# Expert results added into one row per token by accumulating scatters, in a two-layer encoder with a hierarchical mixture of experts

## Chip, cores, metric

One NeuronCore of a Trainium2 chip. The metric is the device time of one execution, in microseconds (us); a lower time is better. All tensors are float32.

## What is computed

Two layers of attention and mixture of experts over 512 tokens of width 1024, then a norm. The part that matters here is the mixture: each token goes to one of four groups of eight experts (the largest of four logits) and inside the group to the two experts with the largest logits.

```python
gprob = softmax(glog); gidx = argmax(glog); gw = gprob[gidx]
elog = elog.reshape(T, 4, 8)[gidx]
top_v, top_i = top_k(elog, 2)
top_w = softmax(top_v) * gw
combine = sum(one_hot(gidx * 8 + top_i, 32) * top_w)
a = einsum('cd,edf->cef', t, w_g); u = einsum('cd,edf->cef', t, w_u)
z = silu(a) * u * combine
y = einsum('cef,efd->cd', z, w_d)
x = x + y
```

32 experts, each 1024 -> 2 x 256 -> 1024. Both experts of a token lie in one group.

## The kernel before, in words

Every engine has its own program, written out by hand (`@block.sync`, `tensor`, `scalar`, `vector`, `gpsimd`); the order of work is the order of these programs, and semaphores join them. Each layer has these stages: norm and transpose of x; 24 projection tiles (`QKV`) mixed with the attention steps (`ORDER`); gates and branch products; the output projection (`out_step`), between whose steps x is transposed and the router's logits are made; then the experts; then the sum into x and the next norm (`last_two`).

**Routing.** VectorE finds group and experts of two token tiles at a time (`choose_group`), writes one-hot rows `asg`, and per token and expert a pair `info` = (row of the result, row of the token), each less 2T; the result's row is token + T for a token's second expert. TensorE counts ranks with a triangular matrix, so each token has a place 0 to 63 (`CAP`) with each of its experts (`rankm`).

**Pairs.** Experts are done two at a time, 16 pairs a layer, 64 places each: 128 partitions. For pair n, `choose` (VectorE) writes the selection matrix `sel[n % 2]`, `where(n)` (TensorE, `read_info`) multiplies it with `info`, four small fp32r matmuls into bank 7, and `slots(n)` (VectorE) turns the result into two columns of integer rows. Empty places get row 2T, out of bounds, and are left out. POOL then gathers the rows of `h2_rows` by DMA (`gather`), TensorE transposes them (`rows_in`), VectorE scales them (`turned`), TensorE does the up-projection (`up_pair`), ScalarE silu, VectorE the product z, TensorE `turn_z` and `down_pair`; ScalarE and VectorE copy one half each of the result from banks 4 and 5 to `yb[n % 2]` (`y_half`), and POOL scatters it to `y_rows` (1024 rows: two per token), after the gather of pair n + 4. `y_half(n)` waits for the scatter of pair n - 2 (`ysc`). `where(n + 3)` runs in pair n's turn. Ahead of pair 0, TensorE runs `where(0)`, `where(1)`, `where(2)`, three matmuls without use (`keep_busy`) and `rows_in(0)`.

**Weights.** A pair has 4 MB of gate and up weights (`gu`) and 2 MB of down weights (`dn`), in three buffers. Pairs 0 and 1 are loaded during the gates, pair 2 during the output projection; pair 3's first parts wait for `gu_free`, given by pair 0's up-projection; pair p waits for pair p - 3. All weight loads, and the loads of the attention's weight tiles (`load_tile`), the half swaps for the rotation (`swap_halves`) and of the results (`yld`) are in SyncE's queue in one written order; gathers and scatters are in POOL's.

**Weights of the tokens.** After the routing counts VectorE computes two weights per token, `wts` columns 6 and 7. They are applied at the end: for each token tile x += yld[first] * w6, x += yld[second] * w7 (lines 1527 and 1532), out of eight loads of 512 KB (line 465).

**Overflow.** If an expert has more than 64 tokens, further rounds run through all pairs (`overflow`, `more_experts`). The counts of these inputs cause none: the trace has 18 loads of whole `gu` pairs, nine per layer, as the first round alone issues.

Lines: 1374 `info`; 1410 `choose`; 1420 `slots`; 757 `read_info`; 501 `keep_busy`; 763 `turn`; 768 `up_step`; 784 `down_step`; 1427 `turned`; 1470 to 1478 the token weights; 1485 z; 1433 and 1087 `y_half`; 1594 gather; 1599 scatter; 363 and 368 loads in parts; 711 the router's logits; 1145 the start of a reciprocal root with a Newton step (`rstd`).

Of the kernel before, what the change touches and what calls it, by code (L numbers as in the profile page):

```python
# [6 lines left out]
FP32 = mybir.dt.float32  # L7
# [8 lines left out]
P = 128  # L16
T = 512
# [99 lines left out]
def hybrid_encoder(nc, x_in, stream, gu_w, dn_w, params, g_rows, consts, masks, out):  # L117
    L = stream.shape[0]
    y_rows = nc.dram_tensor("y_rows", (2 * T, D), FP32, kind="Internal").ap()
# [25 lines left out]
    info = at("info", o, [TT, NE, 2], F32R); o = after(o + 4 * TT * 2 * NE)  # L145
    info_p = at("info_p", o, [TT, 2, 2], F32R); o = after(o + 4 * TT * 4)
    slot = at("slot", o, [PAIRS, 2], I32); o = after(o + 8 * PAIRS)
# [30 lines left out]
    yld = at("yld", R_Q, [2, TT, D], FP32)  # L178
# [43 lines left out]
    idxf = word(2 * 3, 2, 3)  # L222
# [14 lines left out]
    ms_a, ss_a = small[:, 68:72], small[:, 72:76]  # L237
    ge = small[:, 80:96].rearrange("p (t n) -> p t n", n=NGRP)

    ctx = ExitStack()  # L240
    with ctx:
# [49 lines left out]
        yl_ld = [sems(*(f"yl_ld{k}_{t}" for t in range(TT))) for k in range(2)]  # L291
# [45 lines left out]
        def _(sp):  # L337
# [56 lines left out]
            for l in range(L):  # L394
                for i in range(NT):
                    if 4 <= i < NQ + 4:
                        swap_halves(l, i - 4)
                    if i >= 2 or l == 0:
                        load_tile(l, i)
                    if i == NQ + 3:  # L400

                        need(sp, pv_ok, (l + 1) * STEPS)
                    if NQ + 3 <= i < NQ + 3 + 12:
                        load_piece(l, 0, i - NQ - 3)
# [58 lines left out]
                for t in range(TT):  # L463
                    for k in range(2):
                        sp.dma_start(yld[:, k, t, :], y_rows[k * T + t * P:k * T + (t + 1) * P, :]).then_inc(yl_ld[k][t], 16)
            for t in range(TT):
                sp.wait_ge(fin_ok, t + 1)
                sp.dma_start(out[t * P:(t + 1) * P, :], yld[:, 1, t, :]).then_inc(out_st, 16)
# [10 lines left out]
        def _(pe):  # L479
# [25 lines left out]
            for l in range(L):  # L505
# [248 lines left out]
                def read_info(s, src, e0, done):  # L754

                    for t in range(TT):
                        last = mm(bank[7][:, 0:4], sel[:, s, t, :], src[:, t, e0:e0 + 2, :].rearrange("p e n -> p (e n)"),
                                  start=t == 0, stop=t == TT - 1)
                    last.then_inc(done, 1)
# [87 lines left out]
                where(1)  # L847
                where(2)
# [13 lines left out]
                def more_experts(r, p, q):  # L862
# [3 lines left out]
                    read_info(0, info_p, 0, ov_inf)  # L866
# [15 lines left out]
        def _(act):  # L882
# [49 lines left out]
            for l in range(L):  # L932
# [150 lines left out]
                def y_half(n):  # L1083
# [3 lines left out]
                    run(yb[n % 2][:, 0:T], bank[4][:, :], ACT.Copy).then_inc(ya_ok, 1)  # L1087
# [24 lines left out]
        def _(dve):  # L1112
# [12 lines left out]
            ts(info[:, :, :, 1], c(C_TOK, TT).rearrange("p (t o) -> p t o", o=1).to_broadcast([P, TT, NE]), 0.0, None, ALU.add)  # L1125
# [57 lines left out]
            for l in range(L):  # L1183
# [88 lines left out]

                tt(wr, wr, g2_col.rearrange("p (k o) -> p k o", o=1).to_broadcast([P, KD, NLOG]), ALU.mult)
# [59 lines left out]
                def choose_group(g, l=l):  # L1333
# [15 lines left out]
                    v.tensor_copy(idxf[:, :, 0:1], idx_g[:, :, 0:1].bitcast(U32))  # L1349
                    v.drain()  # L1350
                    tt(other, rows(c(C_IOTA, NGRP)).to_broadcast([P, 2, NGRP]), idxf[:, :, 0:1].to_broadcast([P, 2, NGRP]), ALU.not_equal)
# [15 lines left out]
                    v.tensor_copy(idxf[:, :, 1:3], idx_e[:, :, 0:2].bitcast(U32))  # L1367
                    v.drain()
                    for k in range(2):
                        tt(oh12[:, :, k, :], rows(c(C_IOTA, NE)).to_broadcast([P, 2, NE]),  # L1370
                           idxf[:, :, 1 + k:2 + k].to_broadcast([P, 2, NE]), ALU.is_equal)
                    v.drain()
                    tt(asg[:, two, :], oh12[:, :, 0, :], oh12[:, :, 1, :], ALU.add).then_inc(rk_ok, 1)
                    stt(info[:, two, :, 0], oh12[:, :, 1, :], float(T),
                        c(C_TOK + 2 * g, 2).rearrange("p (t o) -> p t o", o=1).to_broadcast([P, 2, NE]), ALU.mult, ALU.add)
# [40 lines left out]
                def slots(n, done):  # L1416

                    for e in range(2):
                        half = slice(e * CAP, (e + 1) * CAP)
                        last = ts(slot[half, n, :], bank[7][half, 2 * e:2 * e + 2], float(2 * T), None, ALU.add)  # L1420
                    last.then_inc(done, 1)
# [47 lines left out]
                dve.wait_ge(ra_ok, 2 * l + 2)  # L1469
                v.tensor_reduce(wts[:, :, 0], ge, AX.X, ALU.add)  # L1470
                ts(wts[:, :, 4:5], wts[:, :, 3:4], 1.0, None, ALU.add)
                v.drain()
                v.reciprocal(wts[:, :, 1:2], wts[:, :, 0:1])
                v.reciprocal(wts[:, :, 5:6], wts[:, :, 4:5])
                v.drain()
                tt(wts[:, :, 6:7], wts[:, :, 1:2], wts[:, :, 5:6], ALU.mult)
                v.drain()
                tt(wts[:, :, 7:8], wts[:, :, 6:7], wts[:, :, 3:4], ALU.mult)
                dve.wait_ge(xgt_ok, n0 + 1)
                turned(0, xtd_ok)  # L1480
                for n in range(PAIRS):
# [7 lines left out]
                    if n + 3 < PAIRS:  # L1489
                        dve.wait_ge(inf_ok, n0 + n + 4)  # L1490
                        slots(n + 3, ix_ok)
                    y_half(n)

                def more_experts(r, p, q):
# [7 lines left out]
                    v.tensor_copy(info_p[:, :, :, :], info[:, :, bass.ds(2 * p, 2), :].bitcast(FP32))  # L1502
# [222 lines left out]
```

## Time and profile before

| | |
|---|---|
| median of 3 runs | 1395.46 us (1393.19 to 1397.24) |
| the profiled execution | 1392.05 us, its span in the trace 1390.1 us |
| TensorE busy | 1234.4 us, 89% |
| VectorE, ScalarE, POOL busy | 42%, 29%, 17% |
| DMA moved | 306.60 MB |
| mean granted TensorE clock | 0.957 of 2.4 GHz |

Times in rows are us from the span's start. "A <- B" reads "A written from B"; what stands in brackets is how long the engine was idle before, and what ended it. Buffer numbers are left out of names: bank 0 to 7 are all "bank", `raw0` and `raw1` are "raw". Busy time of a stage says little by itself; which wait ends last there says what a change is worth. The engine names are PE (TensorE; PEld is its weight load), DVE (VectorE), ACT (ScalarE), POOL (GpSimd) and SP (SyncE), and a q behind a name is its queue of instructions that issue DMAs.

### The profile page before, as it was taken

Reading aid. Unit: us, or ns where it says so; the run is one execution under the profiler, and the core shown is the slowest. Engines: PE = TensorE matmul, PEld = TensorE weight load, DVE = VectorE, ACT = ScalarE, POOL = GpSimd, SP = SyncE. Lnnn points to the kernel's source line nnn. Section 1 sums busy time; section 2 is a strip of 40 time slices with the busy share of each in tenths; the row PEclk is TensorE's granted clock in tenths of the full one; section 3 lists DMA queues with packets and bytes.
Section 4 is the critical chain, followed back from the end, with each engine's and each line's share of the span. In section 5 each row is a group of like instructions: output and inputs, shape, how many; then the busy total and the mean of one; then the engine's idle time right before and its main releaser. Section 6 shows DMA issues by size and latency. Waiting matters only on the chain.

```text
span 1390.1 us, 17251 instructions
## 1 busy us (share of the span) xinstructions
PE 1234.4 (89%) x6360; PEld 807.0 (58%) x6360; DVE 589.2 (42%) x1349; ACT 406.3 (29%) x754; POOL 238.1 (17%) x182
## 2 busy tenths in 40 slices
PE   6999987999998998889589999889999999988970
PEld 4877756788876433333167777667888743433320
DVE  4467687323334222111265777753232342221115
ACT  5333435333342101000243443443332411100002
POOL 0314130122201111111002232302221011111100
PEclk9999999999999999889899999999999989998995
DMA  4423230363475999999634233105537479999985
GB/s 188 129 81 102 76 92 1 122 212 121 139 273 170 360 425 425 424 422 407 251 125 117 83 88 96 54 16 197 181 106 275 164 252 408 422 424 424 419 351 203
DMA packets 69261, 306.60 MB, mean 221 GB/s; under 512 B 11952, under 2 KB 11952, under 8 KB 58944
## 3 DMA queue, kind: packets, MB, share of 16 engines
q1 hardware_dynamic: 58048, 281.57, 53.9%
q0 software_dynamic: 10992, 23.25, 4.5%
q8 instruction: 48, 0.79, 0.2%
q10 hardware_dynamic: 144, 0.76, 0.2%
q14 instruction: 29, 0.24, 0.1%
HBM read 290.33 MB, written 23.07 MB: 225 GB/s over the span
## 4 chain that ended last, share of the span: by engine, by line
PE 63%; DMA 13%; SPq 8%; DVE 7%; ACT 4%; issue 3%; DVEq 2%; POOL 0%; POOLq 0%; ACTq 0%
PE bank L485 13%; PE bank L487 12%; PE bank L486 12%; PE bank L768 9%; DMA gu<-in_gu_w 9%; SPq L363 5%; PE bank L784 4%; SPq L368 3%; PE bank L625 2%; DMA raw<-in_stream 2%; DVEq L1230 1%; PE bank L763 1%; PE bank L557 1%; ACT prob L976 1%; DVE prob L1253 1%
## 5 line engine op out<-in xcount | busy, mean ns | idle before, releaser
L768 PE MATMUL bank<-gu,xgt 128*64 128x512 f32 x1024 | 240.4, 619 | 43.3 <-DMA gu<-in_gu_w 41.4
L485 PE MATMUL bank<-h_hi,w_hi 128*128 128x512 f32 x640 | 253.8, 397 | 6.4 <-DVE h_lo L1190 3.4
L487 PE MATMUL bank<-h_hi,w_lo 128*128 128x512 f32 x640 | 249.4, 390 | 0.0
L486 PE MATMUL bank<-h_lo,w_hi 128*128 128x512 f32 x640 | 249.3, 389 | 0.0
L768 PEld LDWEIGHTS bank<-gu,xgt 128*64 128x64 f32 x1024 | 75.3, 142 | 204.3 <-issue 151.3
L1134 DVE TENSOR_TENSOR w_lo<-raw,w_hi 128x1024 fp32r<-128x1024 f32 x102 | 127.3, 1248 | 147.9 <-ACT w_hi L894 145.9
L485 PEld LDWEIGHTS bank<-h_hi,w_hi 128*128 128x128 f32 x640 | 120.5, 188 | 32.1 <-issue 5.0
L487 PEld LDWEIGHTS bank<-h_hi,w_lo 128*128 128x128 f32 x640 | 120.2, 188 | 25.8
L486 PEld LDWEIGHTS bank<-h_lo,w_hi 128*128 128x128 f32 x640 | 120.6, 188 | 23.6
L894 ACT ACTIVATE w_hi<-raw 128x1024 fp32r<-128x1024 f32 x102 | 107.5, 1055 | 60.4 <-PE bank L487 59.4
L784 PE MATMUL bank<-dn,zt 128*64 128x512 f32 x512 | 116.9, 598 | 6.3 <-ACT zt L1093 2.8
L1485 DVE TENSOR_TENSOR z<-bank,sil 128x256 f32<-128x256 f32 x32 | 13.6, 425 | 232.5 <-ACT sil L1091 232.5
L1564 POOL TENSOR_TENSOR swp<-swp,cst 128x512 f32<-128x512 f32 x34 | 47.8, 1406 | 288.1 <-DMA swp<-pj 288.1
L1091 ACT ACTIVATE sil<-bank 128x256 f32<-128x256 f32 x32 | 12.3, 384 | 267.0 <-PE bank L768 267.0
L1594 POOL DMA_INDIRECT xg<-h_rows,slot x32 | 32.4, 1012 | 329.4 <-DVE slot L1420 300.8
L1579 POOL TENSOR_TENSOR mab<-mab 128x512 f32<-128x512 f32 x16 | 35.2, 2199 | 267.1 <-DVE mab L1303 267.1
L976 ACT ACTIVATE prob<-prob,small 128x256 f32<-128x256 f32 (+2 forms) x96 | 64.7, 675 | 49.1 <-DVE small L1235 49.1
L1433 DVE COPY yb<-bank 128x512 f32<-128x512 f32 x32 | 22.1, 692 | 116.8 <-PE bank L784 63.7
L784 PEld LDWEIGHTS bank<-dn,zt 128*64 128x64 f32 x512 | 33.9, 136 | 64.7 <-issue 53.7
L1253 DVE TENSOR_SCALAR prob<-prob,small 128x256 f32<-128x256 f32 (+2 forms) x96 | 65.3, 722 | 4.3 <-issue 0.7
L1087 ACT ACTIVATE yb<-bank 128x512 f32<-128x512 f32 x32 | 19.1, 597 | 137.5 <-PE bank L784 75.1
L485 PE MATMUL bank<-w_hi,m_hi 128*128 128x512 f32 x128 | 52.4, 410 | 5.2 <-DVE w_lo L1159 5.2
(169 smaller groups left out, 1634.3 us busy)
## 6 DMA issues: line engine op xcount, KB each, us to landing
gu<-in_gu_w SPq DMA_DIRECT2D x18, 4096.0 KB, 33.1
raw<-in_stream SPq DMA_DIRECT2D x112, 512.0 KB, 3.6
dn<-in_dn_w SPq DMA_DIRECT2D x18, 2048.0 KB, 34.0
gu<-in_gu_w SPq DMA_DIRECT2D x32, 1024.0 KB, 14.2
dn<-in_dn_w SPq DMA_DIRECT2D x20, 1024.0 KB, 19.4
gu<-in_gu_w SPq DMA_DIRECT2D x32, 512.0 KB, 5.5
swp<-pj SPq DMA_DIRECT2D x136, 64.0 KB, 2.6
dn<-in_dn_w SPq DMA_DIRECT2D x16, 512.0 KB, 5.7
```

The source lines that it names most:

```text
L363: sp.dma_start(gu[p % RING][:, :, q * w:(q + 1) * w, :].rearrange("p e k n -> p e (k n)"), gu_w[bass.ds(l * PAIRS + p, 1), :, :, q * w * 2 ...
L368: sp.dma_start(dn[p % RING][:, :, f, :], dn_w[bass.ds(l * PAIRS + p, 1), :, :, f * D:(f + 1) * D].rearrange("o e p n -> p (o e) n")).then_ ...
L485: mm(dst, ah, bh, start=start, stop=False)
L486: mm(dst, ah, bl, start=False, stop=False)
L487: return mm(dst, al, bh, start=False, stop=stop)
L768: last = mm(bank[b][e * CAP:(e + 1) * CAP, :], xgt[:, x_s, k, e * CAP:(e + 1) * CAP], gu[w_s][:, e, k, :], start=k == 0, stop=k == KD - 1)
L784: last = mm(bank[4 + half][e * CAP:(e + 1) * CAP, :], zt[:, f, e * CAP:(e + 1) * CAP], dn[w_s][:, e, f, half * T:(half + 1) * T], start=f ...
L894: run(w_hi[i % 2][:, :], raw[:, i % 2, :], ACT.Copy).then_inc(hi_ok, 1)
L976: last = run(p, p, ACT.Exp, bias=nmx[:, 2 * s + h:2 * s + h + 1], scale=-1.0, accum_out=rsum[:, 2 * s + h:2 * s + h + 1])
L1134: tt(w_lo[i % 2][:, :], raw[:, i % 2, :], w_hi[i % 2][:, :].bitcast(FP32), ALU.subtract).then_inc(lo_ok, 1)
L1253: last = ts(p, p, den[:, 2 * s + h:2 * s + h + 1], None, ALU.mult)
L1564: g.tensor_tensor(swp[:, r % 2, :], swp[:, r % 2, :], c(C_SIN, T), ALU.mult).then_inc(sn_ok, 1)
```

## The change

Scatters add into `y_sum`, one row per token, in place of writing into one of two rows. Each result is multiplied by its token's weight when it leaves PSUM. So that no scatter holds a token twice, the experts are laid out anew: position n holds expert 8 (n mod 4) + n div 4, and a pair holds experts of two groups. `y_sum` is set to zero early in each layer by eight stores. The token weights are computed earlier, ahead of the choice for pair 2, spread to a table per token and expert (`wexp`), and read into each pair's places by four further matmuls (fp32, not fp32r) in `where`. For pairs 0 and 1, whose places are read before the table exists, these matmuls follow `where(1)`.

```diff
-    y_rows = nc.dram_tensor("y_rows", (2 * T, D), ...)
+    y_sum = nc.dram_tensor("y_sum", (T, D), ...)
@@ SyncE
+                    if i == 6:
+                        sp.wait_ge(zr_ok, l + 1)
+                        for t in range(TT):
+                            for half in range(2):
+                                sp.dma_start(y_sum[t * P:(t + 1) * P, half * T:(half + 1) * T], zeros[:, :]).then_inc(zr_st, 16)
                     if i == NQ + 3:
                         need(sp, pv_ok, (l + 1) * STEPS)
+                        sp.wait_ge(zr_st, (l + 1) * 2 * TT * 16)
...
                 for t in range(TT):
-                    for k in range(2):
-                        sp.dma_start(yld[:, k, t, :], y_rows[k * T + t * P:k * T + (t + 1) * P, :]).then_inc(yl_ld[k][t], 16)
+                    sp.dma_start(yld[:, t, :], y_sum[t * P:(t + 1) * P, :]).then_inc(yl_ld[t], 16)
@@ TensorE
-                def read_info(s, src, e0, done):
+                def read_rows(s, alone):
                     for t in range(TT):
-                        last = mm(bank[7][:, 0:4], sel[:, s, t, :], src[:, t, e0:e0 + 2, :].rearrange("p e n -> p (e n)"), ...)
+                        last = mm(bank[7][:, 0:4], sel[:, s, t, :], info[:, t, :], start=t == 0, stop=alone and t == TT - 1)
+                def read_weights(s, src, e0, c0, first=False, last_one=True):
+                    for t in range(TT):
+                        last = mm(bank[7][:, c0:c0 + 2], sel[:, s, t, :].bitcast(FP32), src[:, t, e0:e0 + 2], ...)
...
                     if n:
                         pe.wait_ge(ix_ok, n0 + n)
-                    read_info(n % 2, info, 2 * n, inf_ok)
+                    if n > 2:
+                        pe.wait_ge(sw_ok, n0 + n)
+                    last = read_rows(n % 2, n < 2)
+                    if n >= 2:
+                        last = read_weights(n % 2, wexp, 2 * n, 4)
+                    last.then_inc(inf_ok, 1)
...
                 where(0)
                 where(1)
+                pe.wait_ge(wexp_ok, l + 1)
+                read_weights(0, wexp, 0, 4, first=True, last_one=False)
+                read_weights(1, wexp, 2, 6).then_inc(inw_ok, 1)
                 where(2)
                 keep_busy(bank[6][:, :], 3)
                 rows_in(0)
@@ ScalarE, y_half
-                    run(yb[n % 2][:, 0:T], bank[4][:, :], ACT.Copy).then_inc(ya_ok, 1)
+                    act.wait_ge(sw_ok, n0 + n + 1)
+                    run(yb[n % 2][:, 0:T], bank[4][:, :], ACT.Identity, scale=slotw[:, n:n + 1]).then_inc(ya_ok, 1)
@@ VectorE
+                v.memset(zeros[:, :], 0.0).then_inc(zr_ok, 1)
...
-                        by_group = elg[:, j, 0:NE].rearrange("p (g e) -> p g e", e=EPG)
+                        by_group = elg[:, j, 0:NE].rearrange("p (e g) -> p g e", g=NGRP)
...
-                    stt(info[:, two, :, 0], oh12[:, :, 1, :], float(T), c(C_TOK + 2 * g, 2)..., ALU.mult, ALU.add)
...
                 def slots(n, done):
+                    ts(slot[:, n, :], bank[7][:, 0:1], float(2 * T), None, ALU.add).then_inc(done, 1)
+                def slot_weights(n, c0):
                     for e in range(2):
                         half = slice(e * CAP, (e + 1) * CAP)
-                        last = ts(slot[half, n, :], bank[7][half, 2 * e:2 * e + 2], float(2 * T), None, ALU.add)
+                        last = v.tensor_copy(slotw[half, n:n + 1], bank[7][half, c0 + e:c0 + e + 1])
...
-                    v.tensor_copy(yb[n % 2][:, T:D], bank[5][:, :]).then_inc(yd_ok, 1)
+                    ts(yb[n % 2][:, T:D], bank[5][:, :], slotw[:, n:n + 1], None, ALU.mult).then_inc(yd_ok, 1)
...
                 choose(1, 2, sel_ok)
-                for n in range(3):
+                for n in range(2):
                     dve.wait_ge(inf_ok, n0 + n + 1)
                     slots(n, ix_ok)
-                    if n == 0:
-                        choose(0, 2 * 2, sel_ok)
+                dve.wait_ge(ra_ok, 2 * l + 2)
...
+                for t in range(TT):
+                    for k, dst in enumerate((wexp, wexp2)):
+                        stt(dst[:, t, :], c(C_IOTA, NE), idxf[:, t, 1 + k:2 + k], wts[:, t, 6 + k:7 + k].to_broadcast([P, NE]),
+                            ALU.is_equal, ALU.mult)
+                v.drain()
+                tt(wexp[:, :, :], wexp[:, :, :], wexp2[:, :, :], ALU.add).then_inc(wexp_ok, 1)
+                dve.wait_ge(inw_ok, l + 1)
+                for n in range(2):
+                    slot_weights(n, 4 + 2 * n).then_inc(sw_ok, 1)
+                choose(0, 2 * 2, sel_ok)
+                dve.wait_ge(inf_ok, n0 + 3)
+                slots(2, ix_ok)
+                slot_weights(2, 4).then_inc(sw_ok, 1)
...
-                    dve.wait_ge(yl_ld[0][t], (l + 1) * 16)
-                    stt(x[:, t, :], yld[:, 0, t, :], wts[:, t, 6:7], x[:, t, :], ALU.mult, ALU.add)
+                    dve.wait_ge(yl_ld[t], (l + 1) * 16)
+                    tt(x[:, t, :], x[:, t, :], yld[:, t, :], ALU.add).then_inc(x_ok, 1)
                     if t:
                         mean(t - 1, n + t - 1)
-                    v.drain()
-                    dve.wait_ge(yl_ld[1][t], (l + 1) * 16)
-                    stt(x[:, t, :], yld[:, 1, t, :], wts[:, t, 7:8], x[:, t, :], ALU.mult, ALU.add).then_inc(x_ok, 1)
@@ POOL
-                    pool.indirect_dma_start(out=y_rows[:, :], ..., bounds_check=2 * T - 1, oob_is_err=False)
+                    pool.indirect_dma_start(out=y_sum[:, :], ..., bounds_check=T - 1, oob_is_err=False, compute_op=ALU.add)
+                pool.wait_ge(zr_st, (l + 1) * 2 * TT * 16)
@@ host
+    across = [EPG * (n % NGRP) + n // NGRP for n in range(NE)]
```

Behind `dve.wait_ge(ra_ok, 2 * l + 2)` stand the token weights' operations (1470 to 1478), moved there unchanged from behind the routing counts. Weights, router columns and biases are laid out by `across`; the overflow rounds change in the same way.

## Rows read from the trace of the kernel before

**Rows 1.** The page's GB/s, one number per slice of 34.8 us.
```profile
GB/s 188 129 81 102 76 92 1 122 212 121 139 273 170 360 425 425 424 422 407 251 125 117 83 88 96 54 16 197 181 106 275 164 252 408 422 424 424 419 351 203
```

**Rows 2.** Windows: stretch, length, PE, PEld, DVE, ACT, POOL busy, PEclk, DMA share, GB/s.
```profile
454.00:486.00 32.00, 31.74 (x164) 13.26 (x160) 7.93 (x23) 3.39 (x8) 2.98 (x3) 1.00 0.97 360
486.00:546.00 60.00, 59.34 (x297) 23.01 (x296) 16.09 (x49) 6.16 (x14) 10.11 (x10) 1.00 1.01 424
```

**Rows 3.** The chain that ended last: start us, us, what; both layers.
```profile
546.22 42.30 DMA gu<-in_gu_w
...
1225.78 40.09 DMA gu<-in_gu_w
```

**Rows 4.** Timeline, 513 to 535 us: start us, us, engine, line, operation.
```profile
513.80 1.00 POOL L1599 DMA_INDIRECT y_rows<-yb,slot  x1 [0.31 <-issue]
...
526.17 1.01 POOL L1599 DMA_INDIRECT y_rows<-yb,slot  x1 [0.30 <-issue]
...
534.27 0.42 DVE L1485 TENSOR_TENSOR z<-bank,sil 128x256 f32<-128x256 f32 x1 [5.79 <-ACT sil L1091]
```

**Rows 5.** Timeline around the start of pair 0, layer 0.
```profile
443.16 0.90 DVE L1410 TENSOR_TENSOR sel<-cst,small 128x128 fp32r<-128x128 f32 x4
444.09 0.33 DVE L1420 TENSOR_SCALAR slot<-bank 64x2 int32<-64x2 f32 x2
...
444.56 0.98 PE L757 MATMUL bank<-info,sel 128*128 128x4 f32 x4 [0.60 <-DVE slot L1420]
...
445.41 5.31 PE L501 MATMUL bank<-cst 128*128 128x512 f32 x6
...
447.36 0.15 DVE L1470 TENSOR_REDUCE small<-small 128x4 f32<-128x16 f32 x1
...
448.22 0.17 DVE L1478 TENSOR_TENSOR small<-small 128x4 f32<-128x4 f32 x1
...
452.47 7.09 PE L768 MATMUL bank<-gu,xgt 128*64 128x512 f32 x32 [0.88 <-DVE xgt L1427]
...
454.44 5.52 SPq L363 DMA_DIRECT2D gu<-in_gu_w  x4
```

**Rows 6.** Windows, one microsecond before keep-busy; columns as in rows 2.
```profile
444.00:445.00 1.00, 0.43 (x3) 0.47 (x3) 0.37 (x3) 0.00 (x0) 0.83 (x1) 0.50 0.00 0
```

**Rows 7.** Timeline, small operations and keep-busy matmuls at full clock.
```profile
432.92 0.97 PE L711 MATMUL bank<-par,xtr 128*128 128x36 f32 x8
...
436.13 2.82 PE L501 MATMUL bank<-cst 128*128 128x512 f32 x6
...
438.16 0.29 DVE L1355 SCALAR_TENSOR_TENSOR rt<-rt 128x32 f32<-128x32 f32 x2
```

**Rows 8.** Landing of gathers, 436 to 456 us, and of scatters, 452 to 690 us.
```profile
DMA to landing us min/median/max: 3.6/4.1/4.1
...
DMA to landing us min/median/max: 3.2/9.9/16.7
```

**Rows 9.** The page's software DMA queue: packets, MB, share of 16 engines.
```profile
q0 software_dynamic: 10992, 23.25, 4.5%
```

**Rows 10.** Timeline of layer 0's tail, and its eight loads' landing.
```profile
683.72 0.98 POOL L1599 DMA_INDIRECT y_rows<-yb,slot  x1 [15.53 <-DVE yb L1433]
...
686.95 4.76 SPq L465 DMA_DIRECT2D yld<-y_rows  x8
...
690.67 1.28 DVE L1527 SCALAR_TENSOR_TENSOR x<-yld,small,x 128x1024 f32<-128x1024 f32 x1 [2.53 <-DMA yld<-y_rows]
...
702.77 0.16 DVE L1145 RECIPROCAL small<-small 128x1 f32<-128x1 f32 x1
...
DMA to landing us min/median/max: 3.7/7.2/9.9
```

**Rows 11.** Attention of layer 0: one window, and ScalarE's copy of tile 5.
```profile
44.00:54.00 10.00, 10.00 (x45) 8.27 (x45) 5.39 (x4) 2.89 (x4) 3.99 (x4) 1.00 0.44 119
...
60.11 0.60 ACT L963 ACTIVATE pj<-bank 128x512 f32<-128x512 f32 x1 [3.89 <-PE bank L487]
```

More of the change, by code:

```diff
@@ L144, in hybrid_encoder @@
     nsink = at("nsink", o, [8], FP32); o = after(o + 32)
-    info = at("info", o, [TT, NE, 2], F32R); o = after(o + 4 * TT * 2 * NE)
-    info_p = at("info_p", o, [TT, 2, 2], F32R); o = after(o + 4 * TT * 4)
-    slot = at("slot", o, [PAIRS, 2], I32); o = after(o + 8 * PAIRS)
+    info = at("info", o, [TT, 4], F32R); o = after(o + 4 * TT * 4)
+    wexp = at("wexp", o, [TT, NE], FP32); o = after(o + 4 * TT * NE)
+    wexp2 = at("wexp2", o, [TT, NE], FP32); o = after(o + 4 * TT * NE)
+    wexp_p = at("wexp_p", o, [TT, 2], FP32); o = after(o + 4 * TT * 2)
+    slot = at("slot", o, [PAIRS, 1], I32); o = after(o + 4 * PAIRS)
     small = at("small", o, [288], FP32); o = after(o + 4 * 288)
@@ L177, in hybrid_encoder @@
     g_row = at("g_row", R_Q + 40 * KB, [D], FP32)
[L178 removed]
+    yld = at("yld", R_Q, [TT, D], FP32)
+    fin = at("fin", R_Q + 16 * KB, [TT, D], FP32)
+    zeros = at("zeros", R_W + 46 * KB, [T], FP32)
     raw = at("raw", R_S, [2, 1024], FP32)
@@ L237, in hybrid_encoder @@
     ms_a, ss_a = small[:, 68:72], small[:, 72:76]
+    idxf = small[:, 116:128].rearrange("p (t n) -> p t n", n=3)
+    slotw = small[:, 96:96 + PAIRS + 1]
     ge = small[:, 80:96].rearrange("p (t n) -> p t n", n=NGRP)
@@ L290, in hybrid_encoder @@
             "gu_ok", "sil_ok", "z_ok", "zt_ok", "zte_ok", "dn_ok", "ya_ok", "yd_ok")
-        yl_ld = [sems(*(f"yl_ld{k}_{t}" for t in range(TT))) for k in range(2)]
+        yl_ld = sems(*(f"yl_ld{t}" for t in range(TT)))
+        zr_ok, zr_st, wexp_ok, inw_ok, sw_ok = sems("zr_ok", "zr_st", "wexp_ok", "inw_ok", "sw_ok")
         fin_ok, out_st = sems("fin_ok", "out_st")
@@ L751, in _ @@
                 last.then_inc(cnt_ok, 1)
-                def read_info(s, src, e0, done):
+                def read_rows(s, alone):
                     for t in range(TT):
-                        last = mm(bank[7][:, 0:4], sel[:, s, t, :], src[:, t, e0:e0 + 2, :].rearrange("p e n -> p (e n)"),
-                                  start=t == 0, stop=t == TT - 1)
-                    last.then_inc(done, 1)
+                        last = mm(bank[7][:, 0:4], sel[:, s, t, :], info[:, t, :], start=t == 0, stop=alone and t == TT - 1)
+                    return last
+                def read_weights(s, src, e0, c0, first=False, last_one=True):
+                    for t in range(TT):
+                        last = mm(bank[7][:, c0:c0 + 2], sel[:, s, t, :].bitcast(FP32), src[:, t, e0:e0 + 2],
+                                  start=first and t == 0, stop=last_one and t == TT - 1)
+                    return last
                 def turn(s, done):
@@ L1124, in _ @@
             v.memset(rounds_f[:, :], 0.0)
-            ts(info[:, :, :, 1], c(C_TOK, TT).rearrange("p (t o) -> p t o", o=1).to_broadcast([P, TT, NE]), 0.0, None, ALU.add)
+            ts(info[:, :, :], c(C_TOK, TT).rearrange("p (t o) -> p t o", o=1).to_broadcast([P, TT, 4]), 0.0, None, ALU.add)
             for s in (lo_ok, mx_ok):
@@ L1348, in choose_group @@
                     v.drain()
-                    v.tensor_copy(idxf[:, :, 0:1], idx_g[:, :, 0:1].bitcast(U32))
+                    v.tensor_copy(idxf[:, two, 0:1], idx_g[:, :, 0:1].bitcast(U32))
                     v.drain()
-                    tt(other, rows(c(C_IOTA, NGRP)).to_broadcast([P, 2, NGRP]), idxf[:, :, 0:1].to_broadcast([P, 2, NGRP]), ALU.not_equal)
+                    tt(other, rows(c(C_IOTA, NGRP)).to_broadcast([P, 2, NGRP]), idxf[:, two, 0:1].to_broadcast([P, 2, NGRP]), ALU.not_equal)
                     v.drain()
                     for j in range(2):
-                        by_group = elg[:, j, 0:NE].rearrange("p (g e) -> p g e", e=EPG)
+                        by_group = elg[:, j, 0:NE].rearrange("p (e g) -> p g e", g=NGRP)
                         stt(by_group, other[:, j, :].rearrange("p (g o) -> p g o", o=1).to_broadcast([P, NGRP, EPG]), -3.0e38, by_group,
@@ L1366, in choose_group @@
                     v.drain()
-                    v.tensor_copy(idxf[:, :, 1:3], idx_e[:, :, 0:2].bitcast(U32))
+                    v.tensor_copy(idxf[:, two, 1:3], idx_e[:, :, 0:2].bitcast(U32))
                     v.drain()
@@ L1370, in choose_group @@
                         tt(oh12[:, :, k, :], rows(c(C_IOTA, NE)).to_broadcast([P, 2, NE]),
-                           idxf[:, :, 1 + k:2 + k].to_broadcast([P, 2, NE]), ALU.is_equal)
+                           idxf[:, two, 1 + k:2 + k].to_broadcast([P, 2, NE]), ALU.is_equal)
                     v.drain()
                     tt(asg[:, two, :], oh12[:, :, 0, :], oh12[:, :, 1, :], ALU.add).then_inc(rk_ok, 1)
-                    stt(info[:, two, :, 0], oh12[:, :, 1, :], float(T),
-                        c(C_TOK + 2 * g, 2).rearrange("p (t o) -> p t o", o=1).to_broadcast([P, 2, NE]), ALU.mult, ALU.add)
                     v.drain()
@@ L1491, in _ @@
                         slots(n + 3, ix_ok)
+                        slot_weights(n + 3, 4).then_inc(sw_ok, 1)
                     y_half(n)
```

54 lines of the change are left out of this document (28 added, 26 removed).

## The prediction

> **What bounds the kernel now.** I read the GB/s by slice first [rows 1]: in each of the two layers there are about six slices of 34.8 us in which the DMA engines move some 424 GB/s. The table by stage [rows 2] puts the first six in the expert part and shows the engines' share at 1.01 there, that is, full. The chain that ended last [rows 3] says who waits there: TensorE runs ahead over the first eight pairs, one in 12.38 us (two scatters, 513.80 and 526.17, in [rows 4]), and then stands 42.3 us (40.1 in the second layer) on a weight transfer. A pair's weights are 6.29 MB, 14.8 us at 424 GB/s. So the expert part is as long as its bytes, counted from the moment when the first buffer comes free; TensorE, VectorE and ScalarE have 2.4 us per pair to spare. Three places can move the end: the start of pair 0, the work of the DMA engines inside the part, and the tail from the last pair to the next norm.
>
> **Start of pair 0.** Loads of pair 3 are issued only when the first multiplication of pair 0 frees its buffer: up-projection at 452.47, load at 454.44 (`gu_free`) [rows 5]; between the last loads of pair 2 and this one the engines have moments with nothing to do, as 444 to 445 [rows 6]. What delays pair 0 delays all later loads. Before, the second pair's slots are written at 444.09, `where(2)` runs at 444.56 and the three keep-busy matmuls at 445.41. The change puts between them, in layer 0:
> - the weight chain, moved up from 447.36: to 448.39, 1.03 us [rows 5];
> - eight one-hot products of 128x32: two take 0.29 us and one about 0.16 [rows 7], so 0.16 + 7 x 0.13 = 1.1 us; the sum of 128x128, a quarter of the 0.90 us of a choice [rows 5], and a drain, 0.3 us. `wexp_ok` at about 446.6;
> - TensorE, eight small fp32 matmuls, then VectorE, four copies of 64 rows, then the choice for pair 2 (which must now wait, as it overwrites selection buffer 0), then `where(2)` with eight matmuls instead of four. The granted clock is 0.50 here, the 1.2 GHz level, after TensorE had little to do [rows 6], and four selection matmuls take 0.98 us: 2.0 + 0.64 (two slot writes are 0.32) + 0.90 + 2.0, and three hand-overs of 0.14: 6.0 us.
> Keep-busy then starts near 452.5, 7 us later, and pair 0 follows 7.06 us behind it as now. The gathers cover nothing of this: they land 3.6 to 4.1 us after issue [rows 8], before today's keep-busy ends. The second layer has the same order of work. **+7.0 us per layer, +14.0.** At full clock eight fp32 matmuls take 0.97 us [rows 7], which gives 5.0 per layer as the lower end; 8.5, if an fp32 matmul costs half as much again as the fp32r one, is the upper.
>
> **Inside the pairs.** `where(n)` gains four small fp32 matmuls, 0.5 us: 12.9 us against 14.8, so hidden from the fourth pair on. If that cover went (a faster DMA), it would cost 0.5 us a pair. In the first 32 us the rate is 360 GB/s, so DMA still waits for TensorE there: I charge 0.5 us per layer (0 to 1.5), **+1.0**. VectorE's second slot write goes, two copies come, +0.15 us; its multiply and ScalarE's scaled copy replace copies of the same size, in idle time. The new wait for `sw_ok` stands before ScalarE's eviction and before `where(n+1)`, both behind work that ends microseconds later. The removed `info` products (0.22 us, four times) ran beside TensorE's counting: 0. Gathers read the same rows.
>
> **The scatters.** 512 tokens x 2 experts x 4 KB are 4.19 MB per layer; 15 of 16 scatters are issued before the last weights land, 3.93 MB. An add must fetch the old row first. No row shows an accumulating DMA. Lower end: 0, the fetch hides behind the engines' other queue. Upper end: two more passes, 18.5 us per layer. The nearest row is the software queue's own [rows 9]: 23.25 MB for 4.5% of the engines' span, 372 GB/s while it works, so its bytes occupy the engines nearly as the weights do. I take one more pass at the stage's rate, 3.93 / 0.424 = 9.3 us per layer, **+18.5**. The Trainium skill, Collectives: The Full Stack, section The bandwidth ceiling, puts a reducing transfer at 32.35 GB/s against 62.28 for a copying one, because it reads two sources; by that ratio (1.93) the term would be 17.2, an estimate, and the sum 1.3 us lower. No run here shows that ratio.
>
> **Tail.** The last scatter lands 3.2 us after its issue at 683.72 with idle engines [rows 8, 10]. With a fetch: +1.0 us, between 0 and a doubling, 3.2; two layers **+2.0**. Then SyncE issues eight loads in 4.76 us [rows 10], which land 3.7 to 9.9 us after issue, over 690.7 to about 701 [rows 10], one each 1.5 us. Now four land at 690.7, 692.2, 693.7 and 695.2; one addition each, taken at 1.28 us, replaces two operations of 1.28 us (the first at 690.67). The third ends at 695.0, the joint reciprocal step (small operations as in the weight chain of [rows 5], 1.0 us) follows ScalarE's root and ends at 696.4, the fourth addition at 697.7, and the next such step starts at 698.4 instead of 702.77 [rows 10]. **-4.4 us per layer, -8.8**; not the full 5.1 us of removed VectorE work, because the loads and ScalarE's squares are late next.
>
> **Zeroing.** VectorE's memset of 128x512 is under 0.7 us beside a TensorE that is busy 10.00 of 10.00 us [rows 11]. Eight stores of 256 KB stand in SyncE's queue behind load 6 and ahead of the swap of tile 3 and load 7: 4.8 us of issue by the eight loads of [rows 10], 2.1 MB or 4.9 us of transfer. The swap's first user is the copy of tile 5 at 60.11 [rows 11], two tiles on; load 7's comes later still. Taken as 0, at most 2 us per layer. POOL's wait for the stores ends long before.
>
> **Sum:** 14.0 + 1.0 + 18.5 + 2.0 - 8.8 = +26.7 on the profiled execution's own 1392.05 us: 1418.8. The median of the three runs is 3.4 us above that execution, which would give 1422; I take 1420.
>
> **Rivals.**
> 1. The fetch is free. Only start, pairs and tail stay: 14.0 + 1.0 - 8.8 = +6.2, 1398 to 1402. For it: two queues share the engines, and a scatter's landing has room [rows 8]. Against: the engines' share is 1.01 over 486 to 546 us [rows 2], which leaves no idle time for a read.
> 2. Scatters take the pace. Pair m+2's eviction waits for scatter m; that holds VectorE, then z of pair m+3. From [rows 4, 8]: scatter at 513.80, z at 534.27 (two further pairs on), so a landing may take three pair periods less 18.3 us: 18.8 us now, 26 at 14.8 us per pair. Landings are 9.9 us in the median, 16.7 the longest. It decides above 26 us; at 34 a pair takes 17.4 us, 2.0 more than 14.8 and its 0.62 of scatter, over 12 pairs and two layers: 1420 + 48 = 1468. The same family holds two passes in place of one: 1420 + 18.5 = 1438. Against: a scatter alone lands in 3.2 us, so most of its 9.9 us is waiting behind weights, and this does not double. The Trainium skill, DMA: Bandwidth & Descriptors, section SWDGE vs HWDGE vs iDMA, says an engine changes between queues only at packet boundaries; by that rule the wait stays as it is. The trace agrees as far as 3.2 against 9.9 us goes.
> 3. Faster. The start chain costs little: TensorE, fed twice more before keep-busy, stays at 2.4 GHz, where those three matmuls take 2.8 instead of 5.3 us [rows 5, 7]; the small matmuls fall by 2, so the delay is 2.5 us. With a free fetch and pairs: 2 x (2.5 - 4.4) = -3.8, and -5 where the tail gives its full 5.1: 1387 to 1391. It decides below a delay of about 2.3 us per layer, and only with a free fetch. Against: TensorE idles more ahead of keep-busy, not less.
> 4. The change does not do what it says, if pairing across groups altered the counts and brought an extra round (6.3 MB per pair, +240 us). Counts per expert do not depend on pairing: nil.
>
> **Chances.** Forecast (one pass, give or take a third) 0.55; fetch free or nearly 0.20; pace or two passes 0.18; faster 0.07. This kernel can be told from no change beyond about 0.3%, 4.2 us, so a third of the free-fetch case and a part of the third rival's count as the same. Faster 0.06, same 0.10, slower 0.84. The range runs from the free fetch with its start delay (1400) to two passes with the larger ends of start and last scatter (1438 + 7): 1445.
>
> **What would show it.** Up-projection of pair 0 at about 459.5 instead of 452.47, and keep-busy at 452.5; right or wrong to 1 us. Software queue share 4.5% to about 6%; the last pair's up-projection 16 us later than now in layer 0, of which 7 by the start. Scatter landings near 10 to 20 us, and no TensorE wait on VectorE's z. The next norm's step 4.4 us closer to the last scatter's landing. Wrong would be: pair 0 before 456, a DMA part of unchanged length, or TensorE waiting on evictions.

## The result: slower by 2.7%

The changed kernel takes 1431.6 us (median of 4 runs, 1428.8 to 1433.4), the kernel before 1394.3 in the same comparison: ratio 1.0268, 95% interval 1.0234 to 1.0302. The profiled execution took 1429.98 us with a span of 1428.1, 38.0 more than before. The comparisons below go by ratio, because each group of runs has its own runs of the kernel before; a difference in ratio times 1393 us gives microseconds. The change costs +37.3.

The page's DMA queues, and its rows of the scatters and of the two evictions (busy us, then the mean of one in ns):

```profile
q1 hardware_dynamic: 59200, 281.57, 52.9%
q0 software_dynamic: 10992, 23.26, 6.0%
...
L1463 DVE TENSOR_SCALAR yb<-bank,small 128x512 f32<-128x512 f32 x32 | 24.0, 751 | 114.8 <-PE bank L801 85.6
...
L1641 POOL DMA_INDIRECT y_sum<-yb,slot x32 | 50.6, 1582 | 96.5 <-DVE yb L1463 89.1
L1114 ACT ACTIVATE yb<-bank,small 128x512 f32<-128x512 f32 x32 | 22.0, 687 | 147.3 <-PE bank L801 109.5
```

Packets and megabytes of the software queue are those of [rows 9], but its share of the engines went from 4.5% of 1390.1 us to 6.0% of 1428.1, from 62.6 to 85.7 us: the fetches do not count as bytes and do occupy the engines, 23.1 us for 8.39 MB. (The shares are given to 0.1%, so the 23.1 is good to about 1 us.)

The start of pair 0 in layer 0 (timeline, as [rows 5]):

```profile
443.37 0.16 DVE L1444 TENSOR_SCALAR slot<-bank 128x1 int32<-128x1 f32 x1 [1.17 <-PE bank L768]
...
444.57 1.44 DVE L1498 SCALAR_TENSOR_TENSOR wexp<-cst,small 128x32 f32<-128x32 f32 x8
...
446.42 3.57 PE L774 MATMUL bank<-wexp,sel 128*128 128x2 f32 x16 [3.10 <-DVE wexp L1501]
...
450.03 0.68 DVE L1450 COPY small<-bank 64x1 f32<-64x1 f32 x4 [3.66 <-PE bank L774]
450.75 0.90 DVE L1436 TENSOR_TENSOR sel<-cst,small 128x128 fp32r<-128x128 f32 x4
451.70 1.01 PE L768 MATMUL bank<-info,sel 128*128 128x4 f32 x4 [1.70 <-DVE sel L1436]
452.57 1.84 PE L774 MATMUL bank<-wexp,sel 128*128 128x2 f32 x8
...
454.28 5.05 PE L512 MATMUL bank<-cst 128*128 128x512 f32 x6
...
461.08 7.09 PE L785 MATMUL bank<-gu,xgt 128*64 128x512 f32 x32 [0.88 <-DVE xgt L1457]
...
463.05 5.52 SPq L369 DMA_DIRECT2D gu<-in_gu_w  x4
```

The steps stand in the order that the prediction gave. One size is off: eight fp32 matmuls leave sixteen records and take 3.57 us, not 2.0, at the 1.2 GHz level (granted clock 0.50 from 446 to 450). Pair 0 starts at 461.08 against 452.47, though this layer reached the routing 0.8 us earlier.

The four stretches of layer 0's expert part (windows, as [rows 2]):

```profile
463.00:495.00 32.00, 32.00 (x172) 14.09 (x168) 7.53 (x23) 3.29 (x7) 3.59 (x3) 1.00 0.97 366
495.00:559.00 64.00, 64.00 (x343) 28.18 (x343) 17.98 (x55) 6.89 (x14) 13.13 (x10) 1.00 1.02 404
635.00:665.00 30.00, 24.71 (x120) 9.90 (x120) 5.19 (x14) 2.22 (x5) 4.21 (x3) 0.89 1.00 374
665.00:695.00 30.00, 23.86 (x100) 7.14 (x98) 3.21 (x5) 2.14 (x5) 3.10 (x2) 0.94 0.94 347
```

In the middle the engines are full at 404 GB/s in place of 424: the difference of 20 GB/s is what one fetch of each added row makes (five scatters of 0.26 MB in 64 us). In the last 30 us they are not full, 0.94 at 347 GB/s, while TensorE is waiting. The kernel before has this too, and less of it: 0.96 at 382 GB/s in 646 to 676, as far ahead of its last scatter. The share is a mean over sixteen engines, so a reading is that some have finished and others have not. Here the prediction had nothing.

The tail (timeline, as [rows 10]; the last row is the start of the reciprocal step that stood at 702.77):

```profile
702.79 1.55 POOL L1641 DMA_INDIRECT y_sum<-yb,slot  x1 [13.08 <-DVE yb L1463]
...
708.45 1.75 SPq L476 DMA_DIRECT2D yld<-y_sum  x4
...
711.76 2.46 DVE L1572 TENSOR_TENSOR x<-x,yld 128x1024 f32<-128x1024 f32 x2 [2.13 <-DMA yld<-y_sum]
...
719.82 0.16 DVE L1172 RECIPROCAL small<-small 128x1 f32<-128x1 f32 x1 [0.27 <-ACT small L939]
```

The last scatter lands 5.6 us after its issue in place of 3.2; from the first addition to that reciprocal are 8.1 us in place of 12.1. The whole difference of the two traces, by stage (pair 0 is its up-projection's start; the start is measured from the first keep-busy matmul of the stage, 436.13 in [rows 7] and 435.33 now):

| stage | layer 0 | layer 1 | both | predicted |
|---|---|---|---|---|
| start of pair 0 | +9.4 | +8.3 | +17.7 | +14.0 |
| pair 0 to the last scatter's issue | +10.5 | +15.5 | +25.9 | +19.5 |
| last scatter to first addition | +2.0 | +1.7 | +3.7 | +2.0 |
| first addition to that reciprocal, or the end | -4.0 | -5.3 | -9.4 | -8.8 |
| all else, by the span | | | +0.1 | 0 |
| sum | | | +38.0 | +26.7 |

### The profile page after: what moved, and what is told of

It reads as the page before. It is cut to its first block, busy times and chain, and to the rows that moved or that the text cites. A ratio compares the mean times of both kernels' runs of the same rounds, so it can differ in the third digit from the quotient of the medians.

```text
span 1428.1 us, 17809 instructions
## 1 busy us (share of the span) xinstructions
PE 1260.2 (88%) x6616; PEld 834.5 (58%) x6616; DVE 586.0 (41%) x1389; ACT 409.0 (29%) x754; POOL 255.0 (18%) x182
## 4 chain that ended last, share of the span: by engine, by line
PE 60%; DMA 14%; DVE 8%; SPq 8%; ACT 3%; issue 3%; DVEq 2%; POOL 0%; POOLq 0%; ACTq 0%
PE bank L496 12%; PE bank L498 11%; PE bank L497 11%; PE bank L785 9%; DMA gu<-in_gu_w 8%; SPq L369 5%; PE bank L801 4%; SPq L374 3%; DMA raw<-in_stream 2%; PE bank L636 2%; PE bank L774 2%; DVEq L1257 2%; DVE prob L1280 2%; DMA dn<-in_dn_w 1%; ACT prob L1002 1%
## 5 line engine op out<-in xcount | busy, mean ns | idle before, releaser
L1118 ACT ACTIVATE sil<-bank 128x256 f32<-128x256 f32 x32 | 12.3, 384 | 297.9 <-PE bank L785 297.9
L1280 DVE TENSOR_SCALAR prob<-prob,small 128x256 f32<-128x256 f32 (+2 forms) x96 | 70.1, 772 | 4.1 <-issue 0.5
L1463 DVE TENSOR_SCALAR yb<-bank,small 128x512 f32<-128x512 f32 x32 | 24.0, 751 | 114.8 <-PE bank L801 85.6
L1641 POOL DMA_INDIRECT y_sum<-yb,slot x32 | 50.6, 1582 | 96.5 <-DVE yb L1463 89.1
L1114 ACT ACTIVATE yb<-bank,small 128x512 f32<-128x512 f32 x32 | 22.0, 687 | 147.3 <-PE bank L801 109.5
```

What stands on the lines that cost most here:

```text
L1280: last = ts(p, p, den[:, 2 * s + h:2 * s + h + 1], None, ALU.mult)
L1641: pool.indirect_dma_start(out=y_sum[:, :], out_offset=bass.IndirectOffsetOnAxis(ap=slot[:, n, 0:1].bitcast(U32), axis=0), in_=yb[n % 2][:, ...
```

## The experiments

**Write in place of add.** POOL's scatter of the changed kernel without the add. It leaves out the sum of a token's two experts: the later result replaces the earlier.

```diff
-                                            in_=yb[n % 2][:, :], ..., oob_is_err=False, compute_op=ALU.add)
+                                            in_=yb[n % 2][:, :], ..., oob_is_err=False)
```

> The changed kernel with scatters that write in place of adding, so the second expert's result replaces the first (the sum of two experts is left out). Theory A: the add costs one more pass of the scattered bytes and about 2 us on the last landing, 23 us in all over two layers, and the rest of the expert part's growth is TensorE's slower pace: 1408. Theory B: the add is the whole of the growth of the expert parts (10.4 + 15.4 us) and of the landings (4.4): 1401, with the last weights of layer 1 landing 15 us earlier than in the changed kernel relative to pair 0. Rival: the add costs nothing and the pace is all: 1430.

1399.7 us, ratio 1.0054 (1.0028 to 1.0080), 29.8 us less than the changed kernel. Layer 0:

```profile
461.05 3.23 PE L785 MATMUL bank<-gu,xgt 128*64 128x512 f32 x14 [0.88 <-DVE xgt L1457]
...
689.52 0.98 POOL L1641 DMA_INDIRECT y_sum<-yb,slot  x1 [15.46 <-DVE yb L1463]
```

Pair 0 starts as late as in the changed kernel, but the last scatter is issued 228.5 us later (227.9 in layer 1), not 241.7 and 242.8, and on the mean no later than before (231.2 and 227.3), though four more matmuls stand in each pair. The software queue's share is 4.5% again. So the add is all of the growth of the expert part, and the slower pair costs nothing: theory B. The scatter's own instruction on POOL takes 0.98 us again, against 1.55.

**The start as before.** The weight table is moved behind the routing counts, the choice for pair 2 behind the first slots, and pairs 0 to 2 get no weights:

```diff
                 where(1)
-                pe.wait_ge(wexp_ok, l + 1)
-                read_weights(0, wexp, 0, 4, first=True, last_one=False)
-                read_weights(1, wexp, 2, 6).then_inc(inw_ok, 1)
                 where(2)
...
-                for n in range(2):
+                for n in range(3):
                     dve.wait_ge(inf_ok, n0 + n + 1)
                     slots(n, ix_ok)
+                    if n == 0:
+                        choose(0, 2 * 2, sel_ok)
+                v.memset(slotw[:, 0:3], 1.0).then_inc(sw_ok, 3)
```

> The changed kernel with the start of pair 0 as before: weight table after the routing counts, the choice for pair 2 right after the first slots, no weight reading for pairs 0 to 2 (their results are left unweighted). Theory: the 9.4 and 8.4 us of later start pass straight through to the end, so 1431.6 - 17.8 = 1414, pair 0's up-projection near 452 us again. Rival: the later start is partly covered, because loads of pairs 0 to 2 and the gathers were late anyway: 1422 or more.

1412.4 us, ratio 1.0162 (1.0131 to 1.0193): 14.8 us less than the changed kernel, expected 17.8; the two intervals of some 4 us allow that. In its trace the two starts, measured as in the table, are 20.7 us shorter than in the changed kernel's, the expert parts 0.6 and 1.2 us longer (242.3 and 244.0), and the whole execution is 19.9 us shorter. The start passes to the end.

**Both edits.**

> Both edits together. If the costs are separate and additive, about 1388 (A: 1390, B: 1383): below the kernel before, as only the shorter tail (-9.8) and the extra matmuls in each pair stay. If start and scatters hide each other, more than 1395.

1383.4 us, ratio 0.9946 (0.9929 to 0.9964), 44.8 us less than the changed kernel; the two alone sum to 44.6. The costs are separate and add up.

**The add in the kernel before.**

```diff
+                    if i in (6, 12):
+                        sp.wait_ge(zr_ok, l + 1)
+                        for t in range(TT):
+                            for half in range(2):
+                                r = (i // 12) * T + t * P
+                                sp.dma_start(y_rows[r:r + P, half * T:(half + 1) * T], zeros[:, :]).then_inc(zr_st, 16)
...
-                                            ..., bounds_check=2 * T - 1, oob_is_err=False)
+                                            ..., bounds_check=2 * T - 1, oob_is_err=False, compute_op=ALU.add)
```

> The kernel before with the adding scatter alone, into its two rows per token, which sixteen stores set to zero in the attention stage; nothing else is changed. Theory A: one more pass, +19 to +23: 1414 to 1417. Theory B: +30: 1424. Rival (the add is dear only together with the changed order of experts or the slower pace): under +10, below 1405. Software queue share should be 6.0% as in the changed kernel, and TensorE's pair period 12.38 us as before.

1430.1 us, ratio 1.0291 (1.0253 to 1.0329). The expert parts grow by 12.8 and 12.3 us and the way from the last scatter to the first addition by 2.5 and 2.1, with the kernel before's own order, pace and start: 30 us in these stages. The rest of that trace is 7 us shorter than in the kernel before, so that it is only 23 us longer as a whole. It is also the lowest of four runs between 1415.0 and 1435.3; the median is 15 us above it. The other three have a lower granted clock on the mean, 0.941 to 0.947 against 0.957; what lies behind that no trace shows, and it stays open.

So one add costs 12 to 15 us a layer inside the expert part, where one more pass of the bytes is 9.3. What the other 3 to 6 are was the open question. The share below 1 at the end of the part pointed at the way the rows fall on the engines. An expert has 64 places and 19 to 45 tokens (25 to 43 in layer 1), and its tokens took the first places. Whichever partitions come first carry more rows, in each gather and each scatter.

**Places spread over the partitions.** Only a table of constants changes: which place the token of a given rank takes. Now few or many filled places of an expert lie evenly over its blocks of four partitions.

```diff
-                                  c(C_IOTA, CAP).rearrange("p (o n) -> p o n", o=1).to_broadcast([P, 2, CAP]),
+                                  c(C_PLACE, CAP).rearrange("p (o n) -> p o n", o=1).to_broadcast([P, 2, CAP]),
...
+    b = [(np.arange(CAP) >> i) & 1 for i in range(6)]
+    k[:, C_PLACE:C_PLACE + CAP] = b[3] + 2 * b[4] + 4 * b[2] + 8 * (b[5] ^ b[2]) + 16 * b[1] + 32 * b[0]
```

> The changed kernel with the places of an expert's tokens laid over the partitions in another order, so that the 28 to 36 filled places of 64 fall evenly on all eight blocks of four or eight partitions, not on the first ones; same rows, same bytes. The run with writing in place of adding showed the add to cost 14 us per layer inside the expert part, where one more pass of the bytes is 9.3. Theory: the rows lie unevenly over the 16 DMA engines and the fullest one ends the part, so the missing 5 us go and some of the gather's and write's share too: from 240 to 228-234 us per layer between pair 0's up-projection and the last down-projection, 1412 to 1420 in all. Rival (the add holds an engine longer than its bytes say, as by the delay of each fetch): within 3 us of 1431.

1419.3 us, ratio 1.0166 (1.0149 to 1.0183): 14.2 us less. The expert parts, to the last scatter, are 235.2 and 234.5 us in place of 241.7 and 242.8; layer 0:

```profile
460.79 5.80 PE L786 MATMUL bank<-gu,xgt 128*64 128x512 f32 x26 [0.88 <-DVE xgt L1458]
...
695.98 1.55 POOL L1642 DMA_INDIRECT y_sum<-yb,slot  x1 [14.58 <-DVE yb L1464]
```

From 38 to 8 us before the last scatter the engines' share is now 1.03 at 395 GB/s, where it was 0.94 at 347. The same order in the kernel before:

> The kernel before with the same new order of places, nothing else. Theory of uneven engines: two passes (gather, write) in place of three, so about two thirds of the saving of the changed kernel, 4 to 11 us: 1380 to 1388. Rival: 1391, no change.

1386.9 us, ratio 0.9941 (0.9921 to 0.9960), faster than the kernel before by 8.2 us; its parts are 226.3 and 225.1 us, and the share in those last microseconds is 1.02 at 410 GB/s, where it was 0.96 at 382:

```profile
446.06 4.51 PE L769 MATMUL bank<-gu,xgt 128*64 128x512 f32 x20 [0.88 <-DVE xgt L1428]
...
672.40 0.97 POOL L1600 DMA_INDIRECT y_rows<-yb,slot  x1 [15.16 <-DVE yb L1434]
```

With even rows the add costs 234.9 - 225.7 = 9.2 us a layer, from one trace of each: the one pass of 9.3 that the prediction took.

**Places made more uneven,** to tell which partitions share an engine; the kernel before with the line

```diff
+    k[:, C_PLACE:C_PLACE + CAP] = b[3] + 2 * b[4] + 4 * b[5] + 8 * b[1] + 16 * b[0] + 32 * b[2]
```

> The kernel before with a third order of places: an expert's first 32 tokens go to the partitions p with bit 2 clear, so they fill eight blocks of eight partitions evenly, but only every other block of four. If a row's engine follows its block of four partitions, half of the engines get up to 128 rows of a layer against 64 on average (97 at most in the old order): about 36 rows of 4 KB twice over at 26.5 GB/s, 11 us per layer, 1410 to 1416. If it follows blocks of eight, this is as good as the spread order, 1386. If unevenness is not the cause at all, 1393.

1410.5 us, ratio 1.0133 (1.0081 to 1.0185), +18.5; parts of 237.8 and 238.6 us:

```profile
446.98 3.23 PE L769 MATMUL bank<-gu,xgt 128*64 128x512 f32 x14 [0.88 <-DVE xgt L1428]
...
684.76 0.97 POOL L1600 DMA_INDIRECT y_rows<-yb,slot  x1 [15.89 <-DVE yb L1434]
```

This order is even over blocks of eight partitions and uneven over blocks of four, and it is slow: the length follows the blocks of four. The Trainium skill, DMA: Bandwidth & Descriptors, section The descriptor swizzle, gives that assignment of engines for a plain transfer of 128 partitions (each half of 64 has eight engines, taken in turn by blocks of four). These runs agree for gathers and scatters through a list of rows, as far as lengths can tell; no view shows a single engine.

By that rule, and the tokens per expert that the reference's routing gives, the fullest engine's rows in a layer can be counted (64 is the mean). Times the passes (2: gather and write; 3: with a fetch):

| kernel | fullest engine, rows | x passes, mean | part to last scatter, us, mean |
|---|---|---|---|
| before, spread | 73, 74 | 147 | 225.7 |
| before | 97, 87 | 184 | 229.3 |
| changed, spread | 73, 73 | 219 | 234.9 |
| before, uneven | 122, 125 | 247 | 238.2 |
| before, with the add | 97, 87 | 276 | 241.9 |
| changed | 93, 93 | 279 | 242.3 |

A line of 207.3 + 0.125 us per row and pass goes within 0.2 us of five of them and 1.1 of the sixth, over two kernels and three orders. The kernel with the write in place of the add (186) lies 2.4 us below it. Each length is from one trace: the kernels below that keep the order of the kernel before gave 228.0 to 229.8, so agreement to 0.2 us is closer than one trace warrants. If all sixteen engines took both halves in turn instead, the orders "before" and "before, uneven" would have 128 and 127 rows on the fullest and be equally long; they differ by 8.9 us. A row of 4 KB at 424 / 16 = 26.5 GB/s would be 0.155; why the slope is four fifths of that is not settled.

**A mended start,** in the changed kernel with spread places:

```diff
                 where(1)
+                keep_busy(bank[6][:, :], 2)
                 pe.wait_ge(wexp_ok, l + 1)
                 read_weights(0, wexp, 0, 4, first=True, last_one=False)
                 read_weights(1, wexp, 2, 6).then_inc(inw_ok, 1)
-                where(2)
-                keep_busy(bank[6][:, :], 3)
                 rows_in(0)
...
+                        if n == 0 and k == 4:
+                            where(2)
```

> The changed kernel, computing all that it should, with the new order of places and with its start mended: weights of pairs 0 and 1 are read in place of one keep-busy matmul, the choice for pair 2 no longer stands before rows_in(0), and where(2) runs inside pair 0's up-projection. Pair 0 should start 0 to 2 us after the kernel before, not 8.9: 16 to 18 us less than the run with the new order alone. With the theory of uneven engines 1396 to 1404; without it, 1413. It would have to lie under 1391 to be of use; expected not to.

1406.7 us, ratio 1.0070 (1.0053 to 1.0086): 13.4 us less than with spread places alone, not 16 to 18. In the trace, which is of the slowest of the four runs, pair 0 starts at 452.58, as wanted, but (windows):

```profile
448.00:450.00 2.00, 2.00 (x18) 2.00 (x18) 0.00 (x0) 0.00 (x0) 0.00 (x0) 0.97 0.54 156
452.00:454.00 2.00, 1.42 (x4) 0.59 (x6) 1.48 (x5) 0.00 (x0) 0.00 (x0) 0.50 0.81 315
454.00:458.00 4.00, 4.00 (x12) 1.32 (x10) 0.50 (x4) 0.00 (x0) 0.00 (x0) 0.50 0.40 104
```

The granted clock had risen to the 2.4 GHz level (0.97) and fell back to 1.2 GHz (0.50) by 452, after TensorE had been busy 0.99 us of the two from 450 on. Pair 0's first matmuls ran at 1.2 GHz, its buffer came free late, and the DMA engines were at 0.40 in 454 to 458. The part is 4.6 us longer than with spread places alone, in both layers' mean. The edit has two keep-busy matmuls ahead of the weights and none right ahead of `rows_in(0)`; that this is what costs the 4.6 us is argued, and no run put them back.

**The tail alone** in the kernel before, the second expert's row left out:

```diff
-                    for k in range(2):
-                        sp.dma_start(yld[:, k, t, :], ...)
+                    sp.dma_start(yld[:, 0, t, :], y_rows[t * P:(t + 1) * P, :]).then_inc(yl_ld[0][t], 16)
```

> The kernel before with the changed kernel's tail alone: four result loads in place of eight, and one addition per token tile in place of two (the second expert's row of each token is left out). If the shorter tail is worth what the traces of the changed kernel show (4.2 and 5.6 us), 9 to 10 us less than the kernel before: about 1383 where that is 1393. Rival: the tail's gain in the changed kernel came from something else there, and this gives less than 5.

1383.2 us, ratio 0.9924 (0.9899 to 0.9949), -10.6 us, where 9 to 10 were expected. The gain was real and of the size forecast.

**Zero stores alone** in the kernel before, into rows of their own that nothing reads:

```diff
+                    if i == 6:
+                        sp.wait_ge(zr_ok, l + 1)
+                        for t in range(TT):
+                            for half in range(2):
+                                ...
+                                sp.dma_start(other_rows[r:r + P, half * T:(half + 1) * T], zeros[:, :]).then_inc(zr_st, 16)
```

> The kernel before with the eight zero stores per layer and the memset at the changed kernel's place, into a tensor of their own that nothing reads; it computes all. Theory: hidden under the projections, 0, within 3 us of the kernel before. Rival: the swap and the load behind them come late, up to 4 us more.

1391.2 us, ratio 0.9991 (0.9966 to 1.0016): no cost that can be measured. In SyncE's queue the stores took 5.45 us and put the swap of tile 3 off from 49.9 to 53.9; no loss of time came of it.

**where(2) inside pair 0** in the kernel before, and the same with spread places:

```diff
+                        if n == 0 and k == 4:
+                            where(2)
...
-                where(2)
```

> The kernel before with where(2) and its slots moved from ahead of the keep-busy matmuls into pair 0's up-projection. If the start of pair 0 passes straight to the end, and gathers land in time: 1 to 1.5 us earlier per layer, 1388 to 1389. Rival: the gathers of pair 0 become the last to arrive, gain under 1 us in all.

1392.1 us, ratio 0.9987 (0.9966 to 1.0008): not told from no change, nor from the 2 to 3 us expected.

> The kernel before, computing all that it should, with the spread places and where(2) moved into pair 0's up-projection together: the spread order's 0.994 and at most 0.001 to 0.002 more, 1383 to 1387. It lies below both kernels.

1382.7 us, ratio 0.9924 (0.9902 to 0.9947): of the kernels that compute everything the fastest, 10.6 us under the kernel before and 3.4% under the changed one. Its interval overlaps that of the spread order alone, so what `where(2)` adds is not shown.

## Why the prediction was right or wrong, by its own steps

- **What bounds the kernel.** Right in the main: the expert part's length is its DMA work counted from pair 0's start, though not by mean bytes alone (see the scatters). Moving the start moved the end (second and third experiment), and TensorE's pair period of 13.1 us in place of 12.4 did not.
- **Start of pair 0.** The mechanism was right, the size too small: 17.7 instead of 14.0, 9.4 in layer 0 and 8.3 in layer 1 against my upper end of 8.5. The term that missed is the fp32 matmul at the lower clock, 0.45 us each where I took the 0.245 of an fp32r one; in layer 0 three groups of four cost 2.5 us more than assumed. The row I priced the full clock from was misread: the eight records of L711 in [rows 7] are four fp32 matmuls (the loop has four steps), so 0.97 us is 0.24 each, not 0.12. Read rightly it gives 0.49 us at half the clock, near the 0.45 measured.
- **Inside the pairs.** +1.0 was taken. The run without the add shows no cost: its parts are 1.1 us shorter than before on the mean.
- **The scatters.** The step that failed by most: 18.5 against 26. The pass of bytes was sized rightly, 9.2 us measured with even rows. What was missed is that the part ends with the fullest of sixteen engines, not with their mean, as the three orders of places show, and that an add makes the unevenness of the rows count three times instead of twice. [Rows 1 and 2] give mean shares, and I read the mean.
- **Tail.** From the last scatter to the first addition +3.7 for +2.0, within its bounds; loads and additions -9.4 for -8.8.
- **Zeroing.** 0 as forecast, in a run of its own (-1.3 us, -4.7 to +2.2).
- **Rivals.** The free fetch is refuted by the queue's share and by the run without the add. Scatters as the pace: in layer 0's expert part their landings were 13.8 us in the median, 16.2 the longest, far from 26, and pairs did not slow. Two passes: the cost of 12 to 15 us a layer lies between one and two, but is one pass and unevenness. The faster case had a start delay of 2.5 us; it was 8.3 to 9.4.
- **The number.** +37.3 us against +26: in the range, on the forecast side, 11 us short. By the traces (38.0 against 26.7) 6.4 are the expert part, 3.7 the start and 1.7 the landings; the tail gives 0.6 back. No forecast term held the unevenness; that the time is in the range is owed to an upper end meant for two passes. The Trainium skill, Collectives: The Full Stack, section The bandwidth ceiling, has the ratio 1.93 between a copying and a reducing transfer; worked out from it, the added pass would be 8.6 us a layer, an estimate. The measured 9.2 cannot tell that from the full pass of 9.3.

## What to carry to other kernels

Where DMA engines are full, count an accumulating scatter as a read and a write of its rows, and then ask for the fullest engine, not the mean: filled places should be spread over all blocks of four partitions, which here was a table of constants worth 0.6% in the kernel before and 1.0% in the changed one. Work put ahead of the first buffer release costs its full length even if every engine has time to spare later, so a value that is needed only at eviction should not be read before the first gather. A saving at a stage's end (10 us here over two layers) is soon paid back by 0.8 us for each of 32 scatters. And where a row shows a count of records, look up in the kernel how many instructions they are.

## What the runs showed of the hardware

- An adding scatter shows the same packets and bytes as a writing one, and its fetches only in the queue's share: 23.1 us for 8.39 MB, 363 GB/s.
- The add lengthens the scatter's instruction on POOL from 1.01 to 1.58 us, and the last scatter's landing from 3.2 to 5.6 us in layer 0 and from 2.6 to 4.7 in layer 1.
- The length of a stage with full DMA engines follows the rows on the fullest engine, counted by blocks of four partitions: 226 us with at most 74 rows on one, 229 with 97 and 87, 238 with 122 and 125.
- By the timeline, four fp32 matmuls of 128x128 by two columns (eight records) took 1.03 us at 2.4 GHz and 1.84 at 1.2 GHz; four fp32r ones by four columns (four records) 0.59 and 0.98.
- A scaled eviction of 128x512 costs little over a copy: ScalarE 0.687 against 0.597 us, VectorE 0.751 against 0.692.
